# Norms of 512 tokens in two halves, the first four weight tiles in an x pass and a ctx pass, and conditioning slots two tiles later in the load order

## The chip, the core and the metric

One NeuronCore of a Trainium2 chip runs the whole program. The metric is the time of one execution on the device, in microseconds (us). TensorE does the matmuls, VectorE and ScalarE the element-wise work, GpSimd some sums and loads, SyncE's queue (SP) starts the weight loads. In the profile they are PE, DVE, ACT, POOL and SP; PEld is TensorE's loading of the stationary operand.

## The reference

Two transformer blocks on 256 tokens of width 1024. The first has two layers that work on x (256 tokens) and ctx (256 tokens) with the same weights; shift, scale and gate come from a conditioning vector, one set for x and one for ctx:

```python
for layer in range(DEPTH):
    mx = jnp.split(jax.nn.silu(c) @ ada_w[layer] + ada_b[layer], N_MOD, axis=-1)
    mc = jnp.split((jax.nn.silu(c_ctx) @ ada_w[layer] + ada_b[layer])[None, :], N_MOD, axis=-1)
    x = x + 0.5 * mx[2][:, None] * swiglu(modulate(rms_norm(x), mx[0], mx[1]), ffn1_w_gu[layer], ffn1_w_down[layer])
    ctx = ctx + 0.5 * mc[2][:, None] * swiglu(modulate(rms_norm(ctx), mc[0], mc[1]), ffn1_w_gu[layer], ffn1_w_down[layer])
    hx = modulate(rms_norm(x), mx[3], mx[4])
    hc = modulate(rms_norm(ctx), mc[3], mc[4])
    ...
```

hx and hc then go through w_in, attention, a pooling mixer and a Fourier mixer, w_out, and a second swiglu; the ctx part of this is left out in the last layer. The second block (x only: recurrent, gating and convolution mixers, each with an MLP) isn't touched by the change.

## The kernel before

**Layout.** Activations are kept transposed, 128 features by tokens: X[:, k, 0:256] is x and X[:, k, 256:512] is ctx, for k in 0 to 7. A norm of 512 tokens handles both.

**Three matmuls for one.** Every float32 operand is split into a rounded upper part and the rest: ScalarE writes the upper half (whi, nh), VectorE the lower (wlo, nl). `mm3` (L487) issues three matmuls: whi x nh, whi x nl, wlo x nh. A weight tile of 1024 x 128 is 8 of these (24 matmuls), 512 columns wide where x and ctx go together, 256 where x goes alone. `split` (L1108 on ScalarE, L1556 on VectorE) splits a tile; whi and wlo are rings of 4 tiles, so the split of tile m waits until tile m - 4 is done (semaphore slots_done).

**The load order.** All weights come as slots of 512 KB through a ring `raw` of 4 slots, in the order of the list ORDER (L92 to 133). A "main" slot is a weight tile and is free again once VectorE has split it. An "ada" slot is an eighth of a conditioning matrix; TensorE uses it unsplit, two at a time (`ada_pair`, L589: 4 float32 matmuls, L585), and it is free once its pair is done. SP's queue waits in order (`load`, L444): entry n waits for what entry n - 4 held. A conditioning matrix is 8 slots, 4 pairs, 0 to 3.

**Where conditioning is worked in.** The stages ffn1_up0, ffn2_up0 and ffn1_up1 have 5, 5 and 4 groups, each of 8 weight tiles and 4 pairs (`ffn_up`, L610): TensorE runs pair 0 to 3 after tiles 2, 3, 4, 5 of the group, and the slots stand in ORDER right behind those tiles. Pair 3 done, ScalarE copies the sums to a row (`ada_rows`, L1218) and TensorE turns the row into columns (`ada_cols`, L602). in0, the input stage of the mixers in layer 0 (`mixer1`, L806), has 10 tiles and two matrices, 8 pairs, one after each of tiles 1 to 8; row and columns of the first matrix come at tile 5, those of the second around tile 9. in1, of layer 1, has no conditioning; its tiles 0 and 1 (keys and values) are 512 wide, the others 256.

**A norm of 512 tokens** (five: before ffn1_up0, in0, ffn2_up0, ffn1_up1, in1). Squares are summed; TensorE adds over partitions (L511); VectorE takes the mean and the reciprocal (L1582, L1583), before which it makes a "late split", the third tile of the next stage (`rstd_rows`, L1603); ScalarE takes the root (L1168); TensorE spreads it over the partitions (L518). Then `norm_mod` (L1617) goes through k = 0 to 7, x and ctx of each k together: VectorE scales (L1637, tmpb, two buffers), ScalarE adds the shift and rounds (L1158, nh), VectorE takes the lower part (L1627, nl). TensorE takes tiles 0 and 1 of the next stage together, k by k as nl comes (`joint_tiles`, L553), and then the others. Norms of 256 tokens (before ffn2_up1 and later) use the same code with x alone.

**Splits ahead.** ScalarE and VectorE run 3 to 4 tiles ahead of TensorE in the up stages. In `mixer1` of layer 0 they split tile i + 1 before evacuating tile i (L1317, L1851), in layer 1 tile i + 3. ScalarE evacuates tile i of in0 behind that split; TensorE's tile i waits for the evacuation of tile i - 4.

The joint tiles, and in0's order of tiles and pairs:

```python
553  def joint_tiles(dst0, at0, dst1, at1, dyn, w):
556      for k in range(KD):
557          pe.wait_ge(nl_ready, c["nl"] - KD + k + 1)
...
833  joint_tiles(bank(0), in_slot(l, 0), bank(1), in_slot(l, 1), 0, T)
834  for i in range(1, 9):
835      if i > 1:
836          tile(i)
...
861          ada_pair(KD * c["ada"], (i - 1) % 4, 0)
862  tile(9)
```

Of the kernel before, what the change touches and what calls it, by code (L numbers as in the profile page):

```python
# [15 lines left out]
KD = D // P  # L16
# [72 lines left out]
ADA_AFTER = {2: 0, 3: 1, 4: 2, 5: 3}  # L89

# [82 lines left out]
def build(nc, x_in, stream, vec_in, cvec_in, ada_b_in, cst_in, ident_in, fftw_in, poolw_in,  # L173
          gate_in, ws_in, sb_in, out):
    with ExitStack() as ctx:  # L175
# [303 lines left out]
        def _(pe):  # L479
# [16 lines left out]
            def norm(w, split=True, begun=False):  # L496
# [7 lines left out]
                c["nl"] += KD if split else 0  # L504
# [58 lines left out]

            def up4(at, dyn, unit, udyn, w, mlp):
# [45 lines left out]
            def ffn_up(name, w, ada_groups):  # L610
                at = AT[name]
                if ada_groups:
                    with pe.Fori(0, ada_groups) as i:
                        if c["ada"]:

                            pe.wait_ge(ada_row_ready, i + c["ada"])
                        for n in range(8):
                            q = n // 2
                            if n % 2 == 0:

                                pe.wait_ge(up_evac, i * 4 + (c["unit"] + q + 1))
                            if n == 0:
                                joint_tiles(bank(0, w), at, bank(1, w), at + 1, i * 8, w)
                            elif n > 1:
                                out_tile(bank(2 * (q % 2) + n % 2, w), at + n, i * 8, w, nh, nl,
                                         before_last=(lambda: ada_cols_free(c["ada"], i)) if n == 7 else None)
                            if n in ADA_AFTER:
                                ada_pair(KD * c["ada"], ADA_AFTER[n], i)
                        ada_cols()
                    at += 8 * ada_groups  # L630
# [175 lines left out]
            def mixer1(l):  # L806
# [26 lines left out]
                joint_tiles(bank(0), in_slot(l, 0), bank(1), in_slot(l, 1), 0, T)  # L833
                for i in range(1, 9):
                    if i > 1:
# [19 lines left out]
                    if l == 0:  # L855
                        if i == 5:
# [248 lines left out]
        def _(act):  # L1105
# [38 lines left out]
            def norm(w, ord_shift=None, dst=None, split_out=True, begun=False):  # L1144
# [10 lines left out]
                for m in range(KD):  # L1155
                    act.wait_ge(y_ready, c["y"] + m + 1)
                    for s in range(w // S):
                        last = act.activation(dst[:, m, s * S:(s + 1) * S], tmpb[:, m % 2, s * S:(s + 1) * S],  # L1158
                                              ACT.Identity, bias=mod[:, ord_shift, m, s:s + 1])
                    last.then_inc(nh_ready, 1)  # L1160
                c["y"] += KD
# [50 lines left out]
            def up4(at, dyn, u, udyn, w, mlp, local, ldyn):  # L1212
                for q in range(2):
                    split(at + 3 + 2 * q, dyn)
                    unit(at + 2 * q, dyn, u + q, udyn, w, mlp, local + q, ldyn,
                         between=lambda: split(at + 4 + 2 * q, dyn))

# [7 lines left out]
            def ffn_up(name, w, ada_groups):  # L1225
                at = AT[name]
                act.preload_act_table(ACT.Silu)
                local = 0
                if ada_groups:
                    with act.Fori(0, ada_groups) as i:  # L1230
                        for u in range(4):
                            split(at + 2 * u + 3, i * 8, i * 64)
                            if u == 3:
                                ada_rows(c["ada"], i)
                            unit(at + 2 * u, i * 8, c["unit"] + u, i * 4, w, False, u, i * 4,
                                 between=lambda: split(at + 2 * u + 4, i * 8, i * 64))
                    at += 8 * ada_groups
# [7 lines left out]
                c["split"] = at + 4 * left + 3  # L1245
# [15 lines left out]
            def down(name, n_k):  # L1261
                at = AT[name]
                loops = n_k // 4 - 1
                with act.Fori(0, loops) as i:
                    for q in range(4):
                        split(at + 3 + q, i * 4)
                c["split"] = at + 3 + 4 * loops
# [46 lines left out]
            def mixer1(l):  # L1314
                w = mix_w(l)
                for i in range(IN_TILES):
                    split_to(in_slot(l, i) + (3 if l else 1))  # L1317
# [8 lines left out]
                    if l == 0 and i in (5, 9):  # L1326
                        ada_rows(c["ada"], 0)
                        c["ada"] += 1
# [218 lines left out]
        def _(dve):  # L1547
# [69 lines left out]
            def norm_mod(w, l, ord_shift, scale_at, begun=False):  # L1617
# [6 lines left out]
                def lower(m):  # L1624
                    dve.wait_ge(nh_ready, c["y"] + m + 1)
                    for s, part in enumerate(halves(w)):
# [833 lines left out]
```

## Time and profile before

| | |
|---|---|
| median of 3 runs | 3000.35 us (2998.56 to 3000.70) |
| the profiled execution | 3005.61 us |
| its span, first to last instruction | 3003.9 us |
| mean granted TensorE clock | 0.980 of full speed |
| TensorE busy | 2853.6 us |
| weight loads busy | 2485.5 us |
| VectorE busy | 1492.0 us |
| ScalarE busy | 1182.7 us |
| read from HBM | 441.03 MB, 147 GB/s over the span |

The page shows one execution. Busy time is the time in which an engine has an instruction running; matmuls overlap their neighbours, and their ends are modelled, so the start-to-start distance of two matmuls tells the pace, not the duration of one. A wait is the idle time of an engine just before an instruction, with the instruction that released it. The granted clock is TensorE's, 1.00 for 2.4 GHz and 0.50 for 1.2 GHz.

### The profile page before, as it was taken

The page shows a single profiled execution, that of the slowest core. Times are in us where ns is not written, and L with a number is a line of the kernel's source. Part 1 is how long each engine was busy: PE and PEld are TensorE (multiplying, and loading weights), DVE is VectorE, ACT ScalarE, POOL GpSimd, SP SyncE. Part 2 cuts the span into 40 slices and gives each one's busy share as a digit, 9 for nine tenths or more (in the row PEclk, how much of TensorE's full clock was granted, in tenths as well). Part 3 has the DMA queues.
Part 4 walks back from the last instruction along what each step waited for, and adds up shares of the span by engine and source line. Part 5 has one row for each costly group of instructions (what it writes and reads, how often), then busy time and mean ns, then how long its engine had stood idle before and what let it go on. Part 6 is the DMA issues. An engine that isn't in the chain of part 4 may idle for free. (4 is left out here: it accounts for less than half of the span.)

```text
span 3003.9 us, 46242 instructions
## 1 busy us (share of the span) xinstructions
PE 2853.6 (95%) x18122; PEld 2485.5 (83%) x18122; DVE 1492.0 (50%) x2045; ACT 1182.7 (39%) x1717; POOL 197.6 (7%) x224
## 2 busy tenths in 40 slices
PE   7999999889999989999989999999999999998998
PEld 4777876567777867788769998899999999998998
DVE  3323233552323252332555558774566577659764
ACT  3222222442322132321344445553645445455553
POOL 0000011100000000000110002200300000003000
PEclk9999999999999999999999999999999999999999
DMA  6545224024544233532315553455445565552553
GB/s 236 182 154 183 97 100 148 28 70 154 182 149 139 96 123 141 187 102 97 107 50 194 186 176 106 135 188 191 147 154 189 167 193 210 190 172 95 168 191 131
DMA packets 120366, 443.63 MB, mean 148 GB/s; under 512 B 13440, under 2 KB 14848, under 8 KB 119616
## 3 DMA queue, kind: packets, MB, share of 16 engines
q1 hardware_dynamic: 119248, 431.38, 42.2%
q0 software_dynamic: 1008, 10.75, 0.9%
q8 instruction: 73, 1.20, 0.2%
q14 instruction: 37, 0.30, 0.0%
HBM read 441.03 MB, written 1.05 MB: 147 GB/s over the span
## 5 line engine op out<-in xcount | busy, mean ns | idle before, releaser
L1562 DVE TENSOR_TENSOR wlo<-raw,whi 128x1024 fp32r<-128x1024 f32 x672 | 828.0, 1236 | 978.1 <-ACT whi L1116 976.6
L1116 ACT ACTIVATE whi<-raw 128x1024 fp32r<-128x1024 f32 x672 | 706.7, 1054 | 1023.7 <-PE ps L494 635.2
L492 PE MATMUL ps<-nh,whi 128*128 128x512 f32 (+1 forms) x1696 | 626.0, 369 | 39.4 <-DVE wlo L1562 19.2
L493 PE MATMUL ps<-nl,whi 128*128 128x512 f32 (+1 forms) x1696 | 614.9, 363 | 0.0
L494 PE MATMUL ps<-nh,wlo 128*128 128x512 f32 (+1 forms) x1696 | 613.9, 362 | 0.0
L492 PE MATMUL ps<-bh,whi 128*128 128x256 f32 x1664 | 483.1, 290 | 9.4 <-DVE bl L1649 7.0
L493 PE MATMUL ps<-bl,whi 128*128 128x256 f32 x1664 | 472.8, 284 | 0.0
L494 PE MATMUL ps<-bh,wlo 128*128 128x256 f32 x1664 | 472.6, 284 | 0.0
L492 PEld LDWEIGHTS ps<-nh,whi 128*128 128x128 f32 x1696 | 324.3, 191 | 147.2 <-DVE wlo L1562 53.8
L494 PEld LDWEIGHTS ps<-nh,wlo 128*128 128x128 f32 x1696 | 324.0, 191 | 49.8
L493 PEld LDWEIGHTS ps<-nl,whi 128*128 128x128 f32 x1696 | 324.6, 191 | 45.7 <-issue 0.2
L492 PEld LDWEIGHTS ps<-bh,whi 128*128 128x128 f32 x1664 | 320.9, 193 | 17.7 <-DVE bl L1649 12.1
L493 PEld LDWEIGHTS ps<-bl,whi 128*128 128x128 f32 x1664 | 321.4, 193 | 0.5
L494 PEld LDWEIGHTS ps<-bh,wlo 128*128 128x128 f32 x1664 | 321.2, 193 | 0.0
L492 PE MATMUL ps<-mh,whi 128*128 (+1 forms) x1024 | 289.8, 283 | 0.0
L493 PE MATMUL ps<-ml,whi 128*128 (+1 forms) x1024 | 289.8, 283 | 0.0
L494 PE MATMUL ps<-mh,wlo 128*128 (+1 forms) x1024 | 289.8, 283 | 0.0
L494 PE MATMUL ps<-hh,wlo 128*128 (+2 forms) x704 | 256.6, 365 | 0.0
L492 PE MATMUL ps<-hh,whi 128*128 (+2 forms) x704 | 256.6, 365 | 0.0
L493 PE MATMUL ps<-hl,whi 128*128 (+1 forms) x528 | 208.0, 394 | 0.0
L492 PEld LDWEIGHTS ps<-mh,whi 128*128 128x128 f32 x1024 | 196.6, 192 | 0.0
L493 PEld LDWEIGHTS ps<-ml,whi 128*128 128x128 f32 x1024 | 196.6, 192 | 0.0
(214 smaller groups left out, 3040.1 us busy)
## 6 DMA issues: line engine op xcount, KB each, us to landing
raw<-stream SPq DMA_DIRECT2D x800, 512.0 KB, 3.7
head<-stream SPq DMA_DIRECT2D x8, 1024.0 KB, 15.1
gates_w<-gate_in POOLq DMA_DIRECT2D x2, 3328.0 KB, 13.1
cst<-cst_in POOLq DMA_DIRECT2D x2, 1280.0 KB, 5.9
X<-x_in SPq DMA_DIRECT2D x1, 2048.0 KB, 8.0
out<-X SPq DMA_DIRECT2D x8, 128.0 KB, 2.0
fftw<-fftw_in POOLq DMA_DIRECT2D x2, 256.0 KB, 5.9
ws<-ws_in POOLq DMA_DIRECT2D x1, 512.0 KB, 3.9
```

The source lines that it names most:

```text
L492: pe.matmul(dst, w1, rhs_hi, start=start, stop=False)
L493: pe.matmul(dst, w1, rhs_lo, start=False, stop=False)
L494: return pe.matmul(dst, w2, rhs_hi, start=False, stop=stop)
L1116: act.activation(whi[:, at % RING, :], raw[:, n % RING, :], ACT.Copy).then_inc(w_hi_ready, 1)
L1562: dve.tensor_tensor(wlo[:, r, :], raw[:, PLACE["main", at] % RING, :], whi[:, r, :].bitcast(F32), ALU.subtract).then_inc(w_ready, 1)
```

## The change

The 512-token norms go through all k for x, then all k for ctx. Between the halves ScalarE and VectorE split one more tile. In ffn1_up0, in0, ffn2_up0 and ffn1_up1 TensorE runs tiles 0 to 3 for x and then for ctx (`first_four`); in in1 it does so with tiles 0 and 1. In the up stages the first group is written out, with pairs 0 and 1 behind the four tiles; the other groups keep their order. The conditioning slots stand two tiles later in ORDER, behind tiles 4 to 7 of a group. In in0 the pairs move behind later tiles, the splits run three tiles ahead, and the rows are copied before the split. VectorE's late split moves behind the reciprocal. The diff, cut:

```diff
 ADA_AFTER = {2: 0, 3: 1, 4: 2, 5: 3}
+IN_ADA = {3: (0, 1), 4: (2,), 5: (3,), 6: (4,), 7: (5,), 8: (6,), 9: (7,)}
+ADA_LOADED = {4: 0, 5: 1, 6: 2, 7: 3}
+IN_ADA_LOADED = {4: (0,), 5: (1,), 6: (2,), 7: (3,), 8: (4,), 9: (5, 6, 7)}
...
-                if _m in ADA_AFTER:
-                    _ada([_at + ADA_GROUP.index(("ada", 2 * ADA_AFTER[_m] + _n)) for _n in range(2)])
+                if _m in ADA_LOADED:
+                    _ada([_at + ADA_GROUP.index(("ada", 2 * ADA_LOADED[_m] + _n)) for _n in range(2)])
...
-            if 1 <= _m <= KD:
-                _ada([_at + 3 * _m - 1, _at + 3 * _m])
+            for _n in IN_ADA_LOADED.get(_m, ()):
+                _ada([_at + 3 * _n + 2, _at + 3 * _n + 3])
...
+            def half_pair(at, b, h, joint):
+                weights(at + 1)
+                part = slice(h * S, (h + 1) * S)
+                steps = [(k, n) for k in range(KD) for n in range(2)]
+                if not joint:
+                    steps.sort(key=lambda step: step[1])
+                for k, n in steps:
+                    if joint and n == 0:
+                        pe.wait_ge(nl_ready, c["nl"] - 2 * KD + h * KD + k + 1)
+                    last = mm3(ps[:, b + n, part], at + n, k, nh[:, k, part], nl[:, k, part], k == 0, k == KD - 1)
+                    if h and k == KD - 1:
+                        last.then_inc(slots_done, 1)
+            def first_four(at, unit):
+                for h in range(2):
+                    for q in range(2):
+                        if h == 0:
+                            pe.wait_ge(up_evac, unit + q + 1)
+                        half_pair(at + 2 * q, 2 * q, h, q == 0)
...
+                    def group(at, unit, g, i, first):
+                        pe.wait_ge(ada_row_ready, i + g)
+                        if first:
+                            first_four(at, unit)
+                            for n in (2, 3):
+                                ada_pair(KD * g, ADA_AFTER[n], i)
+                        for n in range(4 if first else 0, 8):
...
+                    group(at, c["unit"], c["ada"], 0, True)
+                    with pe.Fori(0, ada_groups - 1) as i:
+                        group(at + 8, c["unit"] + 4, c["ada"] + 1, i, False)
...
-                joint_tiles(bank(0), in_slot(l, 0), bank(1), in_slot(l, 1), 0, T)
+                if l == 0:
+                    first_four(in_slot(l, 0), c["unit"] - 1)
+                else:
+                    half_pair(in_slot(l, 0), 0, 0, True)
+                    half_pair(in_slot(l, 0), 0, 1, True)
...
-                        if i == 5:
+                        if i == 6:
...
-                        ada_pair(KD * c["ada"], (i - 1) % 4, 0)
+                        for n in IN_ADA.get(i, ()):
+                            ada_pair(KD * c["ada"], n % 4, 0)
                 tile(9)
                 if l == 0:
+                    for n in IN_ADA[9]:
+                        ada_pair(KD * c["ada"], n % 4, 0)
...
-                    split_to(in_slot(l, i) + (3 if l else 1))
+                    if l == 0 and i in (6, 9):
+                        ada_rows(c["ada"], 0)
+                        c["ada"] += 1
+                    split_to(in_slot(l, i) + 3)
...
             def rstd_rows(w):
                 add_last(w)
+                inv_of_sums(w)
                 late_split()
-                inv_of_sums(w)
...
+                for h, part in enumerate(halves(w)):
+                    for m in range(KD):
+                        if m >= 2:
+                            dve.wait_ge(nl_ready, c["y"] + m - 1)
+                        dve.scalar_tensor_tensor(
+                            out=tmpb[:, m % 2, part], in0=X[:, m, part], scalar=fix[:, scale_at, m, h:h + 1],
+                            in1=ps[:, 7, part], op0=ALU.mult, op1=ALU.mult).then_inc(y_ready, 1)
+                        if m:
+                            lower(m - 1, h)
+                    lower(KD - 1, h)
+                    c["y"] += KD
+                    if w == T and h == 0:
+                        split_to(c["split"])
```

ScalarE's half of the norm loop changes in the same way. In the up stages the split of an odd tile moves from ahead of a unit to behind the one before, which is the same place in the queue.

## Rows read from the trace of the kernel before

**Rows 1.** The page, part 1: busy us (share) xinstructions of each engine.
```profile
PE 2853.6 (95%) x18122; PEld 2485.5 (83%) x18122; DVE 1492.0 (50%) x2045; ACT 1182.7 (39%) x1717; POOL 197.6 (7%) x224
```
**Rows 2.** TensorE's waits in ffn1_up0, ffn2_up0, ffn1_up1: us in total, times, longest.
```profile
PE ps L492 <- DVE wlo L1562: 4.9, 10, 0.8
...
PE ps L492 <- DVE wlo L1562: 6.3, 10, 2.4
...
PE ps L492 <- DVE wlo L1562: 5.2, 8, 1.0
```
**Rows 3.** The same view over in0.
```profile
PE ps L492 <- DVE wlo L1562: 2.9, 2, 1.7
```
**Rows 4.** Timeline, norm before in0: start us, us, engine, line, [idle before <-releaser].
```profile
446.41 1.66 DVE L1637 SCALAR_TENSOR_TENSOR tmpb<-X,fix,ps 128x256 f32<-128x256 f32 x4 [1.45 <-PE ps L518]
...
449.34 0.77 PE L492 MATMUL ps<-nh,whi 128*128 128x512 f32 x1 [2.97 <-DVE nl L1627]
```
**Rows 5.** Windows: stretch, its us, PE PEld DVE ACT POOL busy, PEclk, DMA, GB/s.
```profile
449.30:454.50 5.20, 5.16 (x12) 4.13 (x13) 5.09 (x13) 2.72 (x6) 0.00 (x0) 0.50 0.00 2
...
1603.50:1608.00 4.50, 4.49 (x21) 4.50 (x22) 4.32 (x11) 2.47 (x5) 0.00 (x0) 0.50 1.00 428
...
1899.00:1905.00 6.00, 5.95 (x28) 5.95 (x29) 5.90 (x11) 2.62 (x5) 0.00 (x0) 0.50 0.50 175
...
494.10:499.00 4.90, 4.88 (x22) 3.02 (x23) 0.22 (x1) 1.03 (x2) 0.00 (x0) 0.65 0.27 82
```
**Rows 6.** Timeline, in1: its norm, and TensorE going from 512 columns to 256.
```profile
1475.70 1.66 DVE L1637 SCALAR_TENSOR_TENSOR tmpb<-X,fix,ps 128x256 f32<-128x256 f32 x4 [1.45 <-PE ps L518]
...
1489.08 0.40 PE L493 MATMUL ps<-nl,whi 128*128 128x512 f32 x1
...
1491.60 0.28 PE L492 MATMUL ps<-nh,whi 128*128 128x256 f32 x1
...
1492.91 0.28 PE L494 MATMUL ps<-nh,wlo 128*128 128x256 f32 x1
```
**Rows 7.** Timeline, the 256-token norm before ffn2_up1.
```profile
1601.76 0.48 DVE L1637 SCALAR_TENSOR_TENSOR tmpb<-X,fix,ps 128x256 f32<-128x256 f32 x1 [1.02 <-PE ps L518]
...
1602.88 0.48 DVE L1627 SCALAR_TENSOR_TENSOR nl<-tmpb,mod,nh 128x256 fp32r<-128x256 f32 x1 [0.24 <-ACT nh L1158]
...
1603.80 0.48 DVE L1627 SCALAR_TENSOR_TENSOR nl<-tmpb,mod,nh 128x256 fp32r<-128x256 f32 x1
...
1603.51 0.55 PE L492 MATMUL ps<-nh,whi 128*128 128x256 f32 x1 [1.79 <-DVE nl L1627]
```
**Rows 8.** Timeline, VectorE's late split in that norm.
```profile
1599.20 1.22 DVE L1562 TENSOR_TENSOR wlo<-raw,whi 128x1024 fp32r<-128x1024 f32 x1
```
**Rows 9.** Pair 0 of ffn1_up0, SP's issues behind it, landings (first; 100 to 175 us).
```profile
59.81 1.06 PE L585 MATMUL ps<-raw,csil 128*32 128x512 f32 x8
...
60.94 1.28 SPq L452 DMA_DIRECT2D raw<-stream  x3
...
DMA to landing us min/median/max: 3.5/3.5/3.5
...
DMA to landing us min/median/max: 3.0/4.3/5.8
```
**Rows 10.** Timeline, TensorE in in0 around the first conditioning row.
```profile
494.12 1.06 PE L606 MATMUL ps<-pick,ada_row 128*128 128x4 f32 x8 [2.37 <-ACT ada_row L1223]
495.10 1.59 PE L585 MATMUL ps<-raw,csil 128*32 128x512 f32 x8
```
**Rows 11.** Timeline, the end of in0: TensorE behind tile 9, VectorE's q scale and first rotary operation.
```profile
531.58 0.95 PE L606 MATMUL ps<-pick,ada_row 128*128 128x4 f32 x8
...
527.50 0.71 DVE L1871 TENSOR_SCALAR qscale<-qscale 128x32 f32<-128x32 f32 x1
...
533.17 0.42 DVE L1880 TENSOR_TENSOR rot<-ps,cst 128x256 f32<-128x256 f32 x1 [0.36 <-PE ps L820]
```
**Rows 12.** The page, part 5: weight loads of one line.
```profile
L493 PEld LDWEIGHTS ps<-nl,whi 128*128 128x128 f32 x1696 | 324.6, 191 | 45.7 <-issue 0.2
```

More of the change, by code:

```diff
@@ L1154, in norm @@
                 act.wait_ge(mod_ready, ord_shift + 1)
[L1155 to L1161, printed above, removed]
+                for h in range(w // S):
+                    part = slice(h * S, (h + 1) * S)
+                    for m in range(KD):
+                        act.wait_ge(y_ready, c["y"] + m + 1)
+                        act.activation(dst[:, m, part], tmpb[:, m % 2, part], ACT.Identity,
+                                       bias=mod[:, ord_shift, m, h:h + 1]).then_inc(nh_ready, 1)
+                    c["y"] += KD
+                    if w == T and h == 0:
+                        split_to(c["split"])
             def root(w):
@@ L1213, in up4 @@
                 for q in range(2):
-                    split(at + 3 + 2 * q, dyn)
+                    if mlp:
+                        split(at + 3 + 2 * q, dyn)
                     unit(at + 2 * q, dyn, u + q, udyn, w, mlp, local + q, ldyn,
                          between=lambda: split(at + 4 + 2 * q, dyn))
+                    if not mlp:
+                        split(at + 5 + 2 * q, dyn)
             def ada_rows(g, gdyn):
@@ L1228, in ffn_up @@
                 local = 0
+                if w == S:
+                    split(at + 3)
                 if ada_groups:
@@ L1244, in ffn_up @@
                 c["unit"] += 2 * left
-                c["split"] = at + 4 * left + 3
+                c["split"] = at + 4 * left + 4
             def mlp_up(name):
@@ L1261, in down @@
             def down(name, n_k):
-                at = AT[name]
+                at = c["split"]
                 loops = n_k // 4 - 1
@@ L1622, in norm_mod, with lower @@
                 dve.wait_ge(rows_ready, c["root"])
[L1624 removed]
+                def lower(m, h):
+                    part = slice(h * S, (h + 1) * S)
                     dve.wait_ge(nh_ready, c["y"] + m + 1)
[L1626 to L1644 removed]
+                    dve.scalar_tensor_tensor(
+                        out=nl[:, m, part], in0=tmpb[:, m % 2, part], scalar=mod[:, ord_shift, m, h:h + 1],
+                        in1=nh[:, m, part].bitcast(F32), op0=ALU.add, op1=ALU.subtract).then_inc(nl_ready, 1)
+                for h, part in enumerate(halves(w)):
+                    for m in range(KD):
+                        if m >= 2:
+                            dve.wait_ge(nl_ready, c["y"] + m - 1)
+                        dve.scalar_tensor_tensor(
+                            out=tmpb[:, m % 2, part], in0=X[:, m, part], scalar=fix[:, scale_at, m, h:h + 1],
[3 more added lines that the diff above has]
+                    lower(KD - 1, h)
+                    c["y"] += KD
+                    if w == T and h == 0:
+                        split_to(c["split"])
             def lower_gain(m, gain):
@@ L1731, in up4 @@
                 for q in range(2):
-                    split(at + 3 + 2 * q, dyn)
+                    if mlp:
+                        split(at + 3 + 2 * q, dyn)
                     done(at + 2 * q + 1, dyn)
@@ L1736, in up4 @@
                          between=lambda: split(at + 4 + 2 * q, dyn))
+                    if not mlp:
+                        split(at + 5 + 2 * q, dyn)
                     if mlp:
@@ L1754, in ffn_up @@
                 local = 0
+                if w == S:
+                    split(at + 3)
                 if ada_groups:
@@ L1771, in ffn_up @@
                 c["unit"] += 2 * left
-                c["split"] = at + 4 * left + 3
+                c["split"] = at + 4 * left + 4
             def mlp_up(name):
@@ L1793, in down @@
             def down(name, n_k):
-                at = AT[name]
+                at = c["split"]
                 loops = n_k // 4 - 1
```

51 lines of the change are left out of this document (15 added, 36 removed).

## The prediction

> **What bounds the kernel now.** The page's first part puts TensorE at 95% busy, VectorE at 50% [rows 1], so the span is TensorE's work plus the places where it waits. I read its waits stage by stage. In the three feed-forward up stages that carry conditioning groups (ffn1_up0, ffn2_up0, ffn1_up1: 14 groups) it waits 28 times for the low half of a weight split, 4.9 + 6.3 + 5.2 = 16.4 us [rows 2]. In in0 it waits 2.9 us for splits [rows 3] and, at 494.1, 2.4 us for a conditioning row [rows 10]. And before each norm's first tile it waits for the lower activations: at in0 the first scaled tile starts at 446.41 (such a time is called t0 from here on), the first matmul at 449.34, t0 + 2.9 [rows 4].
>
> Each such restart runs at half clock. The granted clock is 0.50 (1.2 GHz) over 449.3 to 454.5, with 12 matmuls of 512 columns in 5.16 us, 0.43 each [rows 5]; at 2.4 GHz they start every 0.229 (11 steps from 1489.08 to 1491.60), those of 256 columns every 0.119 (11 steps to 1492.91) [rows 6].
>
> **The norm and the first four tiles** (ffn1_up0, in0, ffn2_up0, ffn1_up1). The trace holds the half-wide chain already: the 256-token norm of ffn2_up1. There the first scaled tile starts at 1601.76 and the first matmul at 1603.51, t0 + 1.75; the lower tiles follow every 0.92 us [rows 7]. So the x pass starts 1.2 us earlier: -1.2. The four tiles become 192 matmuls of 256 columns in place of 96 of 512: 192 x 0.119 - 96 x 0.229 = +0.9. At half clock a 256-column matmul costs 0.214 (21 in 4.49 us) [rows 5]: 21 x 0.095 = 2.0 lost against 12 x 0.2 = 2.4 now, -0.4. Eight lower tiles at 0.92 end at t0 + 7.7; the x pass of tiles 0 and 1, held by the cold clock, ends near t0 + 9.5. ScalarE splits tile 3 only after its last upper tile of x, VectorE after its last lower one: 7.7, some 0.6 of waiting and 1.2 for the split [rows 8] make 9.5 to 9.7, so tiles 2 and 3 may wait 0.2. Their x pass (48 x 0.119 = 5.7) covers VectorE's ctx half, first lower tile at t0 + 11.3, last at 17.4; the ctx pass starts at 15.4 and needs the last after 20. Sum -0.5 per stage (-1.2 + 0.9 - 0.4 + 0.2), **-2.0** in all; bounds -3 and +3 (no more cold loss than half, or 0.9 more waiting in each).
>
> **in1** has only two tiles of 512, nothing between its two passes: the ctx pass waits from t0 + 9.5 to 11.4 and then goes at VectorE's pace, ending at 18.1. Now the pair, begun from t0 = 1475.70, ends where the 256-column tiles begin, at 1491.60 [rows 6], t0 + 15.9: **+2.2**.
>
> **Late split behind the reciprocal.** Now this 1.22 us split ends before TensorE's column sums are used. Moved, it falls into VectorE's wait ahead of the first scaled tile: 1.02 long in a 256-wide norm [rows 7], so two such norms lose 0.25 each, and 1.45 long in a 512-wide one [rows 4], which loses nothing: **+0.5**.
>
> **Loads two tiles later, steady groups.** Now the load of tile 4 stands four entries behind conditioning pair 0 in ORDER, so it starts when TensorE is done with that pair, and tile 3 and pair 1 (5.5 + 1.06 us) don't quite cover queue, landing and both splits; tile 6 likewise: about 0.6 each time [rows 2]. After the change a tile's load waits for a pair three tiles ahead of it. Only a pair's second slot still waits for the pair before, with a 5.5 us tile between the two and 3.5 us to land [rows 9]. All 28 waits go: **-16.4**; bounds -13 and -16.4, if 0.2 stays in each group. Next late would be ScalarE's split, gated by the weight ring four tiles back, as now.
>
> **The first group of each stage.** Here the change adds a wait. After first_four TensorE issues pair 0 and pair 1 with no tile between. Pair 1's second slot (a1') is entry 9 of the stage; entry 5 is pair 0's first, so SP holds the load until pair 0 is done. In the trace pair 0 runs 1.06 us from 59.81, SP issues at 60.94, and that first load lands 3.5 us later [rows 9]. TensorE, its four tiles done and tile 4 queued behind pair 1, stands still for 3.6 us; SP's queue behind a1' (tile 6, pair 2) waits for the same pair anyway, and ScalarE and VectorE have made splits 4 and 5. Four stages, in0 having the same two lines: **+14.4**; bounds 3.1 and 4.4 each (landings of 3.0, the least, and 4.3, the median) [rows 9].
>
> Then the clock. After 2.37 us of idle the row matmuls at 494.12 are still quick, but the conditioning pair at 495.10 takes 1.59 in place of 1.06 [rows 9, 10], and the clock over 494.1 to 499.0 is 0.65 [rows 5]. This is the nearest case, a pair followed by a tile: 0.5 on the pair and 6 x 0.2 on the tile, 1.7. I take 1.7 four times: **+6.8**; bounds 0 (clock held) and 2.6 each (28 matmuls at half clock, as over 1899 to 1905 [rows 5], each 0.094 longer).
>
> **in0 besides that.** Its split waits go (-2.9), and the row wait too: ScalarE copies the row before it waits for the next tile's load (-2.4, and the half-clock stretch behind it, -1.7). Its tail gets worse. Pair 7 then stands behind tile 9, and ScalarE must first split slot 12, whose load waits for pair 7, and only then evacuates tile 9. From pair 7's end: 3.6 to land, 1.2 for the lower split [rows 8] and about as much, 1.1, for the upper, 0.9 for the q scale (0.71) [rows 11] and the conditioning sum: the first rotary operation starts some 6.9 us later. Now the last tile ends at 531.6 and that operation starts at 533.17, 1.6 later [rows 11]. That is 5.3, of which I give 0.8 back, since TensorE's products for the next rotary steps will be ready: +4.5; bounds +1 and +6. Sum **-2.5**.
>
> **The sum**: -2.0 + 2.2 + 0.5 - 16.4 + 14.4 + 6.8 - 2.5 = **+3.0 us**. It stands against the profiled execution, span 3003.9 and time 3005.6; that is 5.3 over the median of the three runs, 3000.35. Carried to the median: 3003.4, said as 3003.5.
>
> **Rivals.**
> 1. *The clock holds over the new stall.* For: 2.37 us of idle left the first instructions behind it quick [rows 10]. Against: the clock fell a microsecond later all the same. Price: -6.8, sum -3.8, 2996.5.
> 2. *Faster: pair 1's second slot is there in time.* Its place is SP's queue in the four first groups, and it decides from the point where a1' lands by pair 0's end. Both terms go, 14.4 + 6.8 = 21.2: sum -18, 2982. For it speaks only that the other three slots of the two pairs are early; against it the landing and the ring.
> 3. *Slower: loads land late in the first groups.* ffn2_up0 has one split wait of 2.4 [rows 2], the longest of all. With 4.4 per stall, 2.6 of cold clock each and the full tail: 3.0 + 3.2 + 3.6 + 1.5 = +11.3, 3011.5.
> 4. *The steady groups keep their waits*, the loads being bound by landing and not by order: +16.4, sum +19.4, 3020. Against: three tiles are 16 us.
> 5. *Weight loads set the pace of the half passes.* A load lasts 0.191 us [rows 12], yet matmuls of 256 columns start every 0.119 in in1 [rows 6], so loads are covered there. If they were not, 432 added loads (96 in each of four stages, 48 in in1) would cost 432 x 0.19 = 82 us, sum +85: 3085. The Trainium skill (TensorE: Matmul & The Clock Gate, Part 3, "The mechanism") says that a weight load overlaps a running matmul only where the two use different row groups, which full tiles don't; by that rule this rival is the outcome, and the trace disagrees, with starts 0.12 apart against loads of 0.19.
>
> **Chances.** Forecast 0.50 (2998 to 3009), rival 1 0.17, rival 2 0.07, rival 3 0.20, rival 4 0.04, rival 5 0.02. A change under 0.2% (6 us) can't be told from none. Faster than 2994.4: rival 2, two fifths of rival 1 (with a small tail), 0.02 of the forecast: 0.16. Slower than 3006.4: rivals 3 to 5 but for 0.03, and a fifth of the forecast: 0.33. Same: 0.51. The range, 2991 to 3012, takes in rival 1 and half of what lies about 3 and leaves out rivals 2, 4 and 5. Cases of both signs hold most of the chance; the forecast's own range is 2998 to 3009.
>
> **What would show it.** Right: no split waits above 0.2 us in the steady groups; one idle stretch of 3.6 us before the second conditioning pair in each of four stages, ended by a DMA into the raw ring, with half clock behind it; the first matmul at t0 + 1.75; matmuls 0.12 apart in the half passes; in1's ctx pass waiting for lower tiles; in0's first rotary operation some 7 us behind the last pair. Wrong: pairs 0 and 1 back to back with no idle, or split waits still heading TensorE's list.

## The result, and the profile after

| | before | after |
|---|---|---|
| median of 5 runs | 3000.35 us (2998.56 to 3004.98) | 3013.86 us (3011.96 to 3016.29) |
| ratio, 95% interval | | 1.0044 [1.0029, 1.0058] |
| profiled execution, its span | 3005.61, 3003.9 us | 3016.29, 3014.6 us |
| mean granted clock | 0.980 | 0.975 |

The change makes the kernel slower by 0.44%. The forecast, 3003.5 us with a range to 3012, was too low: the span of the profiled execution grew by 10.7 us (the median by 13.5) where +3.0 was forecast.

Most of the forecast's signs are there. First the kernel after, TensorE's waits (us in total, times, longest):

```profile
PE ps L497 <- DVE nl L1676: 13.8, 7, 3.2
PE ps L612 <- DMA raw<-stream: 13.5, 4, 3.5
...
PE ps L940 <- DVE kq L1936: 5.5, 2, 3.2
```

The row for lower weights (wlo), 28 waits and 16.4 us in [rows 2], is gone. The first row is the wait for the norms, 18.1 us before. The second is new: four stalls for a load into the raw ring. The third was 2.7 us before and is the one that I had not forecast: 3.2 us of it lie in in0's tail.

One of the four stalls, TensorE's timeline in ffn1_up0 (L612 is a conditioning pair, L497 to L499 tile 4), and the windows behind all four (columns as in [rows 5]):

```profile
65.11 1.07 PE L612 MATMUL ps<-raw,csil 128*32 128x512 f32 x8
69.47 1.94 PE L612 MATMUL ps<-raw,csil 128*32 128x512 f32 x8 [3.29 <-DMA raw<-stream]
71.33 0.80 PE L497 MATMUL ps<-nh,whi 128*128 128x512 f32 x1
...
75.33 0.40 PE L497 MATMUL ps<-nh,whi 128*128 128x512 f32 x1
...
78.88 1.06 PE L612 MATMUL ps<-raw,csil 128*32 128x512 f32 x8
```

```profile
69.40:77.00 7.60, 7.53 (x25) 4.72 (x26) 1.82 (x2) 2.22 (x3) 0.00 (x0) 0.61 0.84 306
479.40:487.00 7.60, 7.50 (x25) 4.73 (x26) 5.11 (x3) 2.43 (x4) 0.00 (x0) 0.64 0.82 288
704.00:712.00 8.00, 7.94 (x26) 5.14 (x27) 1.83 (x2) 2.19 (x3) 0.00 (x0) 0.61 0.77 286
1113.20:1121.00 7.80, 7.75 (x31) 5.10 (x32) 1.83 (x2) 2.43 (x3) 0.00 (x0) 0.80 0.82 304
```

Pair 0 ends, 3.29 us of nothing, then pair 1 takes 1.94 in place of 1.06 and tile 4 runs at half clock up to 75.33. From pair 1 to pair 2 it is 78.88 - 69.47 = 9.41 us.

The norm does what was forecast: in0's first scaled tile starts at t0 = 446.58, the first matmul at t0 + 1.75, and in the half passes matmuls start 0.12 apart:

```profile
448.33 0.55 PE L497 MATMUL ps<-nh,whi 128*128 128x256 f32 x1 [1.78 <-DVE nl L1676]
...
456.00 0.28 PE L497 MATMUL ps<-nh,whi 128*128 128x256 f32 x1
456.12 0.28 PE L498 MATMUL ps<-nl,whi 128*128 128x256 f32 x1
```

To find where the time went I cut the span at the norms: a stage reaches from the start of VectorE's last addition of squares (L1643 here, L1594 before) to that of the next norm. Two such rows of the kernel after, and the same two of the kernel before:

```profile
442.62 0.69 DVE L1643 TENSOR_TENSOR sqsum<-sqsum,tmpb 128x512 f32<-128x512 f32 x1
...
668.09 0.69 DVE L1643 TENSOR_TENSOR sqsum<-sqsum,tmpb 128x512 f32<-128x512 f32 x1
```

```profile
442.62 0.69 DVE L1594 TENSOR_TENSOR sqsum<-sqsum,tmpb 128x512 f32<-128x512 f32 x1
...
659.10 0.69 DVE L1594 TENSOR_TENSOR sqsum<-sqsum,tmpb 128x512 f32<-128x512 f32 x1
```

All stages cut in this way, with the kernels of the next section (their labels stand there). "Rest" is from the last cut to the end of the span; the 21 us ahead of the first cut are left out. Each column is one profiled execution. Stages whose code two kernels share differ by up to 1.6 us here in the feed-forward stages (402.0 and 403.6 in after and e2) and by 3.1 in in1 (127.8 to 130.9 in after, e1, e2, e4, e7 and e8b), so a difference of a few tenths shows nothing.

| stage, us | before | after | e1 | e2 | e4 | e6 | e7 | e8b | e9b |
|---|---|---|---|---|---|---|---|---|---|
| ffn1, layer 0 | 421.3 | 421.6 | 417.3 | 421.3 | 417.3 | 415.2 | 429.9 | 415.1 | 415.5 |
| in0, mixers, out0 | 216.5 | 225.5 | 221.6 | 215.8 | 211.6 | 216.0 | 226.5 | 208.7 | 208.0 |
| ffn2, layer 0 | 410.2 | 409.3 | 406.8 | 409.0 | 406.6 | 403.0 | 419.0 | 402.3 | 403.1 |
| ffn1, layer 1 | 401.9 | 402.0 | 398.8 | 403.6 | 399.0 | 397.2 | 408.9 | 396.5 | 396.3 |
| in1, mixers, out1 | 127.6 | 129.4 | 128.9 | 130.9 | 128.8 | 126.4 | 127.8 | 130.8 | 124.5 |
| rest | 1405.0 | 1405.9 | 1404.9 | 1405.9 | 1405.3 | 1405.3 | 1406.3 | 1404.5 | 1405.4 |

The feed-forward stages kept their lengths, as forecast: what the steady groups gain, the first group gives back. in1 is 1.8 longer (forecast 2.2), which is within its scatter. The surprise is in0's stage: +9.0 us, where the forecast's terms for it come to +2.3 (-0.5 for the norm, +5.3 for stall and clock, -2.5 besides).

Inside it, TensorE is done with tile 9 and pair 7 at 530.6, against 531.58 before [rows 11]: 1.0 us ahead. So all is lost in the tail. Timelines of ScalarE, GpSimd, VectorE and TensorE there, after:

```profile
527.32 1.06 ACT L1157 ACTIVATE whi<-raw 128x1024 fp32r<-128x1024 f32 x1 [24.59 <-DMA raw<-stream]
528.28 0.58 ACT L1390 ACTIVATE up<-ps 128x512 f32<-128x512 f32 x1
```

```profile
528.95 2.54 POOL L2239 TENSOR_TENSOR w<-up 128x1084 f32<-128x1084 f32 x1 [84.32 <-ACT up L1390]
...
537.84 6.62 POOL L2253 TENSOR_TENSOR pc<-w,cst 64x256 f32<-64x256 f32 x8
544.54 2.40 POOL L2255 TENSOR_TENSOR pc<-pc,up 128x1024 f32<-128x1024 f32 x1
```

```profile
537.92 0.41 DVE L1934 TENSOR_TENSOR rot<-ps,cst 128x256 f32<-128x256 f32 x1
538.25 0.59 DVE L1935 TENSOR_TENSOR kq<-kq,cst 128x256 f32<-128x256 f32 x1
538.88 0.83 DVE L1936 TENSOR_TENSOR kq<-kq,rot 128x256 f32<-128x256 f32 x1
...
545.00 2.23 DVE L1935 TENSOR_TENSOR kq<-kq,cst 128x256 f32<-128x256 f32 x1
```

```profile
529.54 1.07 PE L612 MATMUL ps<-raw,csil 128*32 128x512 f32 x8
...
547.74 7.17 PE L940 MATMUL ps<-cst,ab 128*128 128x256 f32 x32 [3.22 <-DVE kq L1936]
```

And in the kernel before, the evacuation of tile 7 (ScalarE), the end of the pooling (GpSimd) and TensorE's same step:

```profile
516.77 0.60 ACT L1341 ACTIVATE up<-ps 128x512 f32<-128x512 f32 x1 [0.72 <-PE ps L494]
```

```profile
532.22 2.36 POOL L2201 TENSOR_TENSOR pc<-pc,up 128x1024 f32<-128x1024 f32 x1
```

```profile
539.94 7.17 PE L899 MATMUL ps<-cst,ab 128*128 128x256 f32 x32 [0.42 <-DVE kq L1882]
```

ScalarE waits 24.59 us with a split whose slot (the first of out0) is loaded only when pair 6 is done, and behind it stands the evacuation of tile 7, which TensorE had finished long before: 528.28, against 516.77 in the kernel before. GpSimd's pooling needs that tile. It ran from 517.45 to 534.6; now it begins at 528.95 and lies beside VectorE's rotary operations. Those that read two tensors from SBUF take 0.6 to 2.2 us in place of 0.41, and from the first rotary operation to TensorE's next step (L940) it is 547.74 - 537.92 = 9.8 us; before, 533.17 [rows 11] to 539.94, 6.8.

### The profile page after: what moved, and what is told of

It reads as the page before. It is cut to its first block and busy times, and to the rows that moved or that the text cites. A ratio compares the mean times of both kernels' runs of the same rounds, so it can differ in the third digit from the quotient of the medians.

```text
span 3014.6 us, 47030 instructions
## 1 busy us (share of the span) xinstructions
PE 2871.0 (95%) x18554; PEld 2522.0 (84%) x18554; DVE 1501.2 (50%) x2045; ACT 1191.7 (40%) x1717; POOL 198.1 (7%) x224
## 3 DMA queue, kind: packets, MB, share of 16 engines
q8 instruction: 82, 1.34, 0.2%
## 5 line engine op out<-in xcount | busy, mean ns | idle before, releaser
L497 PE MATMUL ps<-nh,whi 128*128 128x512 f32 (+1 forms) x1840 | 655.2, 356 | 15.7 <-DVE nl L1676 13.8
L498 PE MATMUL ps<-nl,whi 128*128 128x512 f32 (+1 forms) x1840 | 644.1, 350 | 0.0
L499 PE MATMUL ps<-nh,wlo 128*128 128x512 f32 (+1 forms) x1840 | 643.9, 350 | 0.0
L497 PE MATMUL ps<-bh,whi 128*128 128x256 f32 x1664 | 483.7, 291 | 9.5 <-DVE bl L1698 7.0
L499 PE MATMUL ps<-bh,wlo 128*128 128x256 f32 x1664 | 473.1, 284 | 0.0
L497 PEld LDWEIGHTS ps<-nh,whi 128*128 128x128 f32 x1840 | 358.1, 195 | 112.2 <-issue 66.2
L499 PEld LDWEIGHTS ps<-nh,wlo 128*128 128x128 f32 x1840 | 357.3, 194 | 43.7
L498 PEld LDWEIGHTS ps<-nl,whi 128*128 128x128 f32 x1840 | 358.3, 195 | 40.2 <-issue 0.2
L497 PEld LDWEIGHTS ps<-bh,whi 128*128 128x128 f32 x1664 | 321.6, 193 | 17.9 <-DVE bl L1698 12.0
L499 PEld LDWEIGHTS ps<-bh,wlo 128*128 128x128 f32 x1664 | 321.8, 193 | 0.0
L1764 DVE TENSOR_TENSOR tmpb<-tmpa,ps 128x512 f32<-128x512 f32 (+1 forms) x88 | 54.7, 621 | 520.7 <-PE ps L499 371.1
L497 PE MATMUL ps<-mh,whi 128*128 (+1 forms) x1024 | 289.8, 283 | 0.0
L499 PE MATMUL ps<-mh,wlo 128*128 (+1 forms) x1024 | 289.8, 283 | 0.0
L499 PE MATMUL ps<-hh,wlo 128*128 (+2 forms) x704 | 256.6, 365 | 0.0
L497 PE MATMUL ps<-hh,whi 128*128 (+2 forms) x704 | 256.6, 365 | 0.0
L498 PE MATMUL ps<-hl,whi 128*128 (+1 forms) x528 | 208.0, 394 | 0.0
L497 PEld LDWEIGHTS ps<-mh,whi 128*128 128x128 f32 x1024 | 196.6, 192 | 0.0
```

Source lines behind the costliest of these rows:

```text
L497: pe.matmul(dst, w1, rhs_hi, start=start, stop=False)
L498: pe.matmul(dst, w1, rhs_lo, start=False, stop=False)
L499: return pe.matmul(dst, w2, rhs_hi, start=False, stop=stop)
L1764: dve.tensor_tensor(tmpb[:, u % 2, 0:w], tmpa[:, u % 2, 0:w], src, ALU.mult).then_inc(up_evac, 1)
```

## Experiments

The times of a kernel stand against the runs of the kernel before on the same chip. Diffs are against the changed kernel where nothing else is said.

**e1: pair 0 between the passes.**

```diff
@@ first_four
                 for h in range(2):
+                    if h:
+                        ada_pair(KD * g, 0, 0)
                     for q in range(2):
@@ group: pair 0 no longer behind the passes (in0 alike)
-                            for n in (2, 3):
-                                ada_pair(KD * g, ADA_AFTER[n], i)
+                            ada_pair(KD * g, 1, i)
```

> The changed kernel with one step moved: in the first four tiles of the four 512-token stages (three feed-forward first groups and the layer-0 mixer input) conditioning pair 0 runs between the x pass and the ctx pass instead of behind both, so that the slot which pair 1 waits for comes free 10 us earlier. Theory (the forecast's own term: the stall before pair 1 is real and stands on the path, with the clock lost behind it): the four stalls of 3.29 to 3.48 us go to under 1 us, pair 1 goes from 1.94 back to about 1.1 us and the tile behind it runs at the full clock; 4 x (3.4 + about 1.7) = 20 us off the changed kernel, about 2994 us; with half a microsecond of wait left at each, 2996. Rival (the wait for the load only stood in for work that is late anyway, so that another wait takes its place): the row of the conditioning slots vanishes, but the stages keep their lengths and the time stays at 3012 to 3016.

Measured: 0.9985 [0.9976, 0.9994] of before, span 2999.3, so 15.3 us less than the changed kernel (20 expected). TensorE's waits; its timeline at the first and the third stall; and windows of 10 us from the pair behind each of the four:

```profile
PE ps L614 <- DMA raw<-stream: 7.8, 4, 2.2
```

```profile
67.87 1.06 PE L614 MATMUL ps<-raw,csil 128*32 128x512 f32 x8 [2.21 <-DMA raw<-stream]
74.54 1.06 PE L614 MATMUL ps<-raw,csil 128*32 128x512 f32 x8
...
694.66 1.61 PE L614 MATMUL ps<-raw,csil 128*32 128x512 f32 x8 [2.05 <-DMA raw<-stream]
```

```profile
67.80:77.80 10.00, 9.93 (x50) 6.66 (x51) 3.05 (x3) 3.13 (x4) 0.00 (x0) 1.00 0.67 247
473.80:483.80 10.00, 9.94 (x50) 6.67 (x51) 6.38 (x4) 4.24 (x6) 0.00 (x0) 1.00 0.69 240
694.60:704.60 10.00, 9.94 (x43) 6.15 (x44) 3.05 (x3) 3.23 (x4) 0.00 (x0) 0.83 0.58 213
1100.90:1110.90 10.00, 9.94 (x50) 6.67 (x51) 3.05 (x3) 3.12 (x4) 0.00 (x0) 1.00 0.78 276
```

The theory holds, with a remnant: 1.5 to 2.2 us of each stall stay, since pair 1's first slot still waits for tile 4's split. In three of the four stages the clock stays at 1.00, and pair 1 to pair 2 is 74.54 - 67.87 = 6.67 us against 9.41. In the other, ffn2_up0, pair 1 takes 1.61, the clock over the window is 0.83, and pair 2 follows after 8.26 us. The 6.67 prices the clock behind the full stalls: the changed kernel's 9.41, 9.18, 9.52 and 8.13 less 6.67 each make 9.6 us. e1 gives back 13.5 - 7.8 = 5.7 of the stalls and 9.6 - 1.6 = 8.0 of the clock, 13.7 us, and by the table its four stages are 13.9 shorter. The rival fell.

**e2: splits held back in in0's tail.**

```diff
@@ ScalarE, mixer1
+                    if l == 0 and i == 9:
+                        split_to(in_slot(l, i) + 1)
...
-                    split_to(in_slot(l, i) + 3)
+                    if l or i < 9:
+                        split_to(in_slot(l, i) + 3 if l else min(in_slot(l, i) + 3, in_slot(l, 9)))
@@ VectorE, mixer1
-                    split_to(in_slot(l, i) + 3)
+                    split_to(in_slot(l, i) + 3 if l else min(in_slot(l, i) + 3, in_slot(l, 9) + (i == 9)))
```

> The changed kernel with one thing put back: in the layer-0 mixer input, ScalarE and VectorE no longer split the weight slots of the next matrix ahead of the evacuations of tiles 7 and 8; their splits stop at the slot of tile 9 until tile 9 itself, as before the change. Theory (the stage's loss is ScalarE standing 24.6 us on the load of a slot that pair 6 holds, so that tile 7 is evacuated 11.5 us late, and so GpSimd's pooling runs beside VectorE's rotary work): tile 7 is evacuated at once, GpSimd's pooling is over before the rotary work begins, the first rotary operation comes about 2.5 us after the last conditioning pair instead of 7.3, the rotary chain takes 6.8 us instead of 9.8, and the stage from the norm's sum of squares to the next falls from 225.5 to about 217 us: 8 to 9 us off, about 3005. Rival (the tail is set by the conditioning rows and the modulation that follow the last pair, whatever the splits do): the pooling moves, but the first rotary operation stays 7 us after the last pair and at most 3 us are gained, 3011 or more.

Measured: 1.0002 [0.9993, 1.0012] of before, span 3007.7; in0's stage 215.8, 9.7 us less (8 to 9 expected). The span fell by 6.9 alone; ffn1 of layer 1 and in1, whose code is the same, are 3.1 longer in this execution. The same tail:

```profile
516.18 0.60 ACT L1393 ACTIVATE up<-ps 128x512 f32<-128x512 f32 x1 [13.60 <-PE ps L499]
...
516.86 1.99 POOL L2242 TENSOR_TENSOR w<-up 128x1084 f32<-128x1084 f32 x1 [72.32 <-ACT up L1393]
...
532.95 0.42 DVE L1937 TENSOR_TENSOR rot<-ps,cst 128x256 f32<-128x256 f32 x1 [0.36 <-PE ps L854]
533.29 0.41 DVE L1938 TENSOR_TENSOR kq<-kq,cst 128x256 f32<-128x256 f32 x1
...
538.79 7.17 PE L940 MATMUL ps<-cst,ab 128*128 128x256 f32 x32 [0.33 <-DVE kq L1939]
```

Tile 7 is evacuated 12.1 us earlier, the pooling ends at 533.29, as the first rotary multiply begins, and all of that stage's loss is gone. The first rotary operation starts 2.5 us behind the last pair's end (530.48), and L940 5.8 us behind it. The rival fell: the rows that follow the last pair don't set the tail.

**e3: GpSimd held.**

```diff
                 pool.wait_ge(z_ready, 10 * l + 8)
+                if l == 0:
+                    pool.wait_ge(qk_ready, 5 * (l + 1))
```

> The changed kernel with GpSimd held: its pooling in the layer-0 mixer waits until VectorE has finished the rotary operations, so nothing of it lies beside them; all else as changed. Theory (VectorE's operations are slowed by GpSimd working at the same time): the rotary multiply and add go back from 0.83 to about 0.42 us each and the chain from first rotary operation to last from 9.8 to under 7.5 us, although the transfers in that stretch are as before; what follows is later, since the pooling's result is then late, so the total may rise by up to 10 us. Rival (the slow operations come from transfers or from waits for TensorE, GpSimd only coincides): they stay at about 0.8 us.

Measured: one run, 3023.9 us, span 3022.2. The timelines of VectorE and TensorE:

```profile
537.00 0.41 DVE L1934 TENSOR_TENSOR rot<-ps,cst 128x256 f32<-128x256 f32 x1
537.33 0.41 DVE L1935 TENSOR_TENSOR kq<-kq,cst 128x256 f32<-128x256 f32 x1
537.78 0.43 DVE L1936 TENSOR_TENSOR kq<-kq,rot 128x256 f32<-128x256 f32 x1
```

```profile
529.90 1.06 PE L612 MATMUL ps<-raw,csil 128*32 128x512 f32 x8
...
543.30 7.17 PE L940 MATMUL ps<-cst,ab 128*128 128x256 f32 x32
```

Without GpSimd beside them the rotary operations take 0.41 to 0.43 each, and first rotary operation to L940 is 6.3 us instead of 9.8. DMA moved 155 GB/s over 536 to 544 here and 0 over 540 to 548 in the changed kernel, so the rival's transfers don't slow them. The first rotary operation starts 6.0 us behind the last pair's end, against 7.3 in the changed kernel and 2.5 in e2. So the tail's loss has two parts: some 3.6 us by which ScalarE's blocked splits delay the rotary work, and 1.3 + 3.5 = 4.8 us by GpSimd. The 1.3 lie ahead of the rotary work: VectorE's last split and the q scale take 1.56 and 1.24 us beside GpSimd and 1.23 and 0.17 here. The stage is 228.9 us, 3.4 longer than in the changed kernel, because the pooling, now last, is waited for (6.4 us at L960); the other 4.2 of the 7.6 us of span lie in the other stages, whose code is the same.

**e6: the load order alone,** on the kernel before.

```diff
+ADA_LOADED = {4: 0, 5: 1, 6: 2, 7: 3}
...
-                if _m in ADA_AFTER:
-                    _ada([_at + ADA_GROUP.index(("ada", 2 * ADA_AFTER[_m] + _n)) for _n in range(2)])
+                if _m in ADA_LOADED:
+                    _ada([_at + ADA_GROUP.index(("ada", 2 * ADA_LOADED[_m] + _n)) for _n in range(2)])
```

> The kernel before with only one part of the change: in the groups of the three feed-forward stages the conditioning slots are loaded two tiles later; the norms, the passes and the layer-0 mixer stay as they were. Theory (28 waits of a steady tile for its lower weights come from the load order, and nothing else pays for them): those waits of 19.2 us in all go, about 16.4 us of it in the steady groups, 2984 us; in the first groups, where the tiles are not yet run in passes, pair 1 finds its slot in time. Rival (the load order brings the stall of 3.3 to 3.5 us before pair 1 by itself, passes or not): up to 3 x 5 us come back, 2994 to 3000. Second rival (the waits go but are given back, as the stage lengths of the changed kernel, equal to before within 1 us, might suggest): no change, 2999 to 3002.

Measured: 0.9925 [0.991, 0.9941] of before, span 2984.1. The three feed-forward stages lose 6.1, 7.2 and 4.7, 18.0 us in all. TensorE's waits, and the timeline of the first two pairs of ffn1_up0:

```profile
PE ps L493 <- DVE wlo L1563: 3.0, 2, 2.4
```

```profile
59.27 1.07 PE L586 MATMUL ps<-raw,csil 128*32 128x512 f32 x8
65.93 1.06 PE L586 MATMUL ps<-raw,csil 128*32 128x512 f32 x8
```

Two split waits are left, both in in0, whose code is unchanged; no pair waits for a load, and the pairs are 6.66 us apart, a tile and a pair. The change held a gain of 20 us; both rivals fell.

**e7: the passes alone.**

```diff
-ADA_LOADED = {4: 0, 5: 1, 6: 2, 7: 3}
+ADA_LOADED = {2: 0, 3: 1, 4: 2, 5: 3}
```

> The changed kernel with one part undone: in the feed-forward groups the conditioning slots are loaded where they were before the change, two tiles earlier; the passes, the norms and the mixer input stay as changed. It is the counterpart of the load order alone, which took 20 us off the span. Theory (the stall before pair 1 comes from running pairs 0 and 1 back to back behind four tiles with four slots in the ring, so it is the passes' own; the load order brings none): the stall of 3.3 to 3.5 us stays in the three first groups, the steady groups' 28 waits for lower weights come back, and the feed-forward stages are 5 to 7 us longer each than in the changed kernel, 3030 us or more. Rival (the later loads make the stall): the stalls vanish, the split waits return, and the time is within 6 us of the changed kernel's.

In this kernel the fourth weight tile behind the last group of each of the three stages is split out of another tile's slot, so its products are of other weights. Measured: 1.0118 [1.0101, 1.0135] of before, span 3039.3; TensorE's waits:

```profile
PE ps L497 <- DVE wlo L1611: 22.5, 30, 2.7
...
PE ps L612 <- DMA raw<-stream: 14.5, 4, 3.9
```

The stalls stay with the old load order and are absent in e6 with the new one, so they are the passes' own. The feed-forward stages are 8.3, 9.8 and 6.9 longer than in the changed kernel, two of them more than the 5 to 7 expected.

**e4: both repairs** (e1 and e2 together).

> The changed kernel with both repairs at once: pair 0 between the x pass and the ctx pass in the four stages, and in the layer-0 mixer input the splits of the next matrix's slots held back to tile 9. If the two losses are separate they add: the profiled span was 3014.6 changed, 2999.3 with the first repair, and the stage of the layer-0 mixer went from 225.5 to 215.8 us with the second; 2999.3 - 9.7 = about 2990 us of span, the mixer's stage 221.6 - 9.7 = about 212 us. If they are one loss seen twice (the late pair 1 in the mixer input makes the late splits), the mixer's stage stays at 215 or more.

Measured: 0.9958 [0.9942, 0.9975] of before, span 2990.0, in0's stage 211.6. They are separate losses and add.

**e8, e8b: pair 1's slots a tile earlier.** On e4:

```diff
+FIRST_LOADED = {3: 0, 4: 1, 6: 2, 7: 3}
-IN_ADA_LOADED = {4: (0,), 5: (1,), 6: (2,), 7: (3,), 8: (4,), 9: (5, 6, 7)}
+IN_ADA_LOADED = {3: (0,), 4: (1,), 6: (2,), 7: (3,), 8: (4,), 9: (5, 6, 7)}
...
+                _loaded = ADA_LOADED if _g else FIRST_LOADED
@@ e8b besides: ScalarE's and VectorE's group loops, the first group apart
+                    group(at, c["unit"], c["ada"], 0, 0)
+                    with act.Fori(0, ada_groups - 1) as i:
+                        group(at + 8, c["unit"] + 4, c["ada"] + 1, 4, i)
```

> As both repairs together, and in the four stages' first groups the slots of pairs 0 and 1 are loaded one tile earlier, so that pair 1's second load needs only pair 0's slot and no longer the split of tile 4's weights, which waits for the first tile's end. With pair 0 alone moved, 1.7 to 2.2 us of stall were left before pair 1 (7.8 us in four). Theory: they go, with about one microsecond of slow clock behind each; 4 x 3 = 12 us less than both repairs alone, a span of about 2978 us, below the load order alone (2984.1). Rival (tile 4's weights now land later, behind pair 1's, and the wait moves to tile 4): the row of conditioning slots vanishes, a row for the lower weights takes its place, and the time is that of both repairs alone.

> As e8, with ScalarE's and VectorE's first group of each feed-forward stage written out apart from the loop, so that the splits of the later groups read the slots in which their own weights lie (in e8 they read a neighbour's, one load away). Theory: the waits stay as in e8: none before pair 1, no wait of a steady tile for lower weights; feed-forward stages of about 415.5, 403.5 and 397 us, the layer-0 mixer 209, a span of about 2982 us. Against both repairs alone that is 8 us, against the 12 forecast for e8. The first feed-forward stages then equal those of the load order alone (415.2, 403.0, 397.2): what the passes bring there is nothing. Rival (e8's splits were early because they read the wrong load, and the right one comes later): waits of steady tiles for lower weights return, 3 to 6 us a stage.

In e8, tiles 4 and 5 of every group but the first are split out of a conditioning slot two entries on, so their products are of other weights. Measured: e8 0.9938 [0.9921, 0.9954], span 2982.4, 7.6 us below e4 (expected 12); e8b 0.9917 [0.9904, 0.9931], span 2979.3, 10.7 us below e4 (expected 8). In e8b no conditioning pair waits for the raw ring, and no row of steady tiles takes its place: four waits for lower weights, 1.3 us in all and at most 0.4, are left in the whole kernel.

**e9, e9b: no split between the halves in in1,** on e8 and e8b.

```diff
@@ norm on ScalarE, norm_mod on VectorE
-                    if w == T and h == 0:
+                    if w == T and h == 0 and ord_shift != MOD(1, 3):
```

> As the run before, and in layer 1's mixer input the weight split that the changed kernel puts between the two halves of the norm is left to the tile loop. Theory (the forecast's term for that stage: 1.7 us of the wait before the ctx pass is that split on ScalarE and VectorE): the stage of layer 1's mixer, 129.4 us changed and 127.6 before, falls by 1.7 us; the others keep theirs. Rival (the split is only moved and then delays the first tiles' evacuation or the third tile's weights): no change within half a microsecond.

> As the run before, without the split between the norm's halves in layer 1's mixer input. Theory, after e9: that stage falls by 3 to 5 us, to about 126 us, more than the 1.7 us of the wait itself, and the rest is unchanged: a span of about 2978 us, a ratio to the kernel before of 0.992 to 0.993, level with the load order alone (0.9925) or just below. Rival (e9's gain in that stage was its slots' doing): within 1 us of the run before.

In e9 the same tiles as in e8 are split out of conditioning slots. Measured: e9 0.9924 [0.9907, 0.994], span 2976.8, in1's stage 125.7 against 130.8 in e8, so 5.1 less where 1.7 was expected; e9b 0.991 [0.9895, 0.9924], span 2974.1, in1's stage 124.5 against 130.8 in e8b and 129.4 in the changed kernel, 6.3 less than e8b where 3 to 5 were expected. Both rivals fell. TensorE's timeline at the ctx pass and a window behind it in e8b, then that window in e9b:

```profile
1458.70 0.36 PE L499 MATMUL ps<-nh,whi 128*128 128x256 f32 x1 [1.90 <-DVE nl L1686]
```

```profile
1458.00:1473.00 15.00, 14.30 (x101) 13.77 (x102) 10.51 (x18) 8.72 (x17) 0.00 (x0) 0.89 0.28 78
```

```profile
1458.00:1473.00 15.00, 15.00 (x116) 13.97 (x116) 12.26 (x17) 10.34 (x17) 0.00 (x0) 1.00 0.40 132
```

The wait is gone and the clock stays up. By an estimate from these rows that is 1.9 + 0.11 x 15 = 3.6 of the 6.3 us. The rest isn't explained: it lies in the mixers behind, where TensorE's clock over 1503 to 1533 was 0.82 in e8b and 0.94 in e9b, and part of it can be in1's scatter. e9b beats both kernels, by 0.9% and 1.3%.

## Why the prediction was wrong

**Right.**
- *Steady groups, -16.4*: e6's three stages lose 18.0.
- *Norm and first four tiles, -0.5 a stage*: e8b, where the passes have no stall, stands against e6, which has none of them, at -0.1, -0.7 and -0.7 in the feed-forward stages. e9b, the same as e8b in these stages, stands at +0.3, +0.1 and -0.9. So the term is small, but its size and sign aren't shown.
- *in0 besides its tail*: the norm's -0.5 and -2.9 - 2.4 - 1.7 make -7.5; e8b's stage, with tail and stall mended, is 7.7 below before.
- *The stall*: 13.5 us measured, 14.4 forecast, in the place and for the reason given.
- *in1*: +1.8 against +2.2, and a wait of 1.67 us before the ctx pass is there. The agreement of the sizes is luck: kernels with this in1 read 127.8 to 130.9, those with the old one 126.4 and 127.6. And the forecast didn't see that two things stand behind it: the split between the halves costs 5.1 (e9 against e8) or 6.3 us (e9b against e8b), and without it in1 is 3.1 below before.
- *Late split, +0.5*: no run isolates it; "rest" is 0.9 longer, within its scatter.
- *Rivals 1, 2 and 4* fell (the clock drops, the stalls are there, the steady waits are gone). *Rival 5* fell once more: 0.12 us between starts, loads of 0.19. *Rival 3* came nearest, 3011.5. Its late landings aren't there (the stalls are 3.3 to 3.5, not 4.4), its 2.6 of slow clock each came near (2.4), and its full tail, +6, was still too small.

**Wrong, first: in0's tail.** The step was "5.3, of which I give 0.8 back, since TensorE's products for the next rotary steps will be ready: +4.5". The first rotary operation does start 7.3 us behind the last pair, 6.9 forecast, but that is partly luck: without GpSimd it is 6.0 (e3), and the q scale's 0.71 in the forecast was itself a row beside GpSimd, 0.17 alone. What else the moved splits touch was left out. The same advance of the splits that I priced at tile 9 holds ScalarE at tile 7 too, for 24.59 us; TensorE doesn't wait for that tile, so I left it out, but GpSimd does. Its pooling, 11.5 us late, then lies beside the end of the splits and the rotary chain, which lasts 3.0 longer than before. With 1.2 more on the way to the next norm, which is within the scatter there (e8b, its tail mended, has 1.6 more), the tail costs 5.7 + 3.0 + 1.2 = 9.9 by the rows, and 9.7 by e2, in place of 4.5. By e3 about half of it, 4.8, is GpSimd's, a term that the forecast put at nothing.

The price stood in the trace of the kernel before, in a row that I had not used:

```profile
533.52 1.34 DVE L1881 TENSOR_TENSOR kq<-kq,cst 128x256 f32<-128x256 f32 x1
```

That multiply ended at 534.86, 0.28 us after GpSimd's last operation (534.58), and the following ones took 0.41. After the change, the one from 545.00 ends at 547.23, 0.29 after GpSimd's of 544.54 to 546.94. So do the six other rotary operations with two SBUF inputs from 538.25 on: each ends 0.28 to 0.29 us after the GpSimd operation beside it. The Trainium skill (SBUF — State Buffer, "Who interferes with whom") says that a VectorE instruction with two SBUF inputs contends with a GpSimd instruction that reads SBUF, because its second input comes through a read interface that the two share, and calls the shared ports an exclusive lock. The trace agrees, also in what it spares: L1934, with one input from PSUM, stays at 0.41 beside GpSimd.

**Wrong, second: the clock behind the stalls.** "I take 1.7 four times: +6.8" measured 9.6 (against e1's 6.67): at the first stall 0.87 on the pair, as against 0.5, and some nine slow matmuls of tile 4, not six. The nearest row, a pair behind 2.37 us of idle [rows 10], was a milder case; the bound of 2.6 each was the better guess.

**The sum by the runs**: steady groups -18.0, passes -1.6 (three feed-forward stages), stall and clock 19.0 there (e8b against after) and 7.1 in in0 (e8b against e2, which has the same tail), in0 besides -7.7, tail 9.7, in1 1.8, rest 0.9 make 11.2; the span grew by 10.7. That the stages' terms close is no evidence: each stage's differences run from the kernel before over the mended ones to the changed kernel, so they must add up to its change. What tests them are the prices by rows. For the tail these are 9.9 against 9.7. For stall and clock they are 13.5 + 9.6 = 23.1 against 26.1; the 3.0 us between are open, and no larger than what stages with the same code differ by. Against the forecast's +3.0 the tail is 5.2 over (9.7 for 4.5) and the clock 2.8; together they are more than the miss of 7.7, which smaller terms bring down.

## What to carry to other kernels

A reordering has to be followed to every reader of what moves, not just to the engine that bounds the kernel: an evacuation that the bottleneck doesn't wait for may start a third engine, and that one may land beside the critical chain. Before moving work so that two engines overlap, look in the trace for the same operation alone and beside the other; one odd duration in a repeated group (1.34 among 0.41) is a sign of the price. And test the parts of a change apart: here one dictionary of load positions held 20 us of gain that the other parts spent.

## What was not expected of the hardware

The length of a stall alone didn't settle what the clock did behind it. Over the 10 us from the pair that had waited, the granted clock stayed at 1.00 behind 1.54, 1.97 and 2.21 us in e1, and behind 1.28, 1.68 and 2.26 in e4; but it was 0.83 in ffn2_up0 of both, behind 2.05 and 1.87. Behind the full stalls of 3.3 to 3.5 it was 0.61 to 0.80 over some 8 us. What sets ffn2_up0 apart isn't shown. Taking away two fifths of the stall gave back 8.0 of the 9.6 us that the clock had cost.

VectorE's operations with two SBUF inputs lasted as long as GpSimd's let them, 0.59 to 2.23 us for a 0.41 us multiply; from 540 to 548 DMA was at 0 GB/s, so there no transfer is involved.
